# A diffusion backbone step: hT chunk 0 rebuilt on GpSimd, the conv taps run through, and the layer-norm work moved ahead among the value blocks

### Which function is being tuned?

```python
def combined_projection(h, w_in):
    u = h @ w_in
    conv_in = u[..., :2 * D_CONV]
    qkv = u[..., 2 * D_CONV:2 * D_CONV + 3 * D_ATTN].reshape(B, T, 3, N_HEADS_NA, HEAD_DIM)
    gates = jax.nn.sigmoid(u[..., 2 * D_CONV + 3 * D_ATTN:])
...
def conformer_conv_branch(u, dw_w, dw_b, ln_g, ln_b, w_pw):
    val, gate = jnp.split(u, 2, axis=-1)
    v = val * jax.nn.sigmoid(gate)
    v = lax.conv_general_dilated(v, dw_w[:, None, :], ...) + dw_b   # 31 taps, 512 channels
    v = jax.nn.silu(layer_norm(v, ln_g, ln_b))
    return v @ w_pw
...
    hid = (jax.nn.silu(jnp.einsum('becd,edf->becf', xe, w_gate))
           * jnp.einsum('becd,edf->becf', xe, w_up))
    ye = jnp.einsum('becf,efd->becd', hid, w_down) * g[..., None]
```

### What was edited?

GpSimd adds chunk 0 of hT as soon as the last step of the projection has used it. VectorE runs the 31 taps of the last channel tile without a break, signals the end of the convolution, and then adds chunks 1 and 2. TensorE's waits for hT go by the new signals. The modulation columns, the layer norm's sums and squares, the deviations and the Silu groups move ahead among the twenty blocks. ScalarE's `ada_rows` stands ahead of its wait for hT. In the first expert `sample(0, 0)` now comes after `prompt(0, 2)` and `prompt(0, 3)`, as in the other experts, and VectorE does `weight_rest(0, 0)` before `xe_rest(0)`.

```diff
@@ -585,6 +585,11 @@
                     ks = slice(4 * half, 4 * half + 4)
                     nc.gpsimd.tensor_tensor(gw_down[j % 2][:, ks, :], ws[j % 2][:, ks, :], g_hi_at(j)[:, ks, :].bitcast(F32),
                                             ALU.subtract).then_inc(wl_ok, 1)
+            pool.wait_ge(u_ready, 44)
+            for c in range(KD):
+                nc.gpsimd.tensor_tensor(hT[:, c, 0:512], g_up[c][:, 0, 0:512].bitcast(F32), g_down[c][:, 0:512].bitcast(F32),
+                                        ALU.add).then_inc(pool_sum, 1)
+
             pool.wait_ge(conv_done, 1)
             pool.wait_ge(qk_free, 16)
             def bias_rows(hp, h):
@@ -636,11 +641,11 @@
             pool.wait_ge(x1_ok, 18)
             pool.wait_ge(o6_done, 19)
             nc.gpsimd.tensor_tensor(mt6[:, 0:2, :], mt6[:, 0:2, :], g1row[:, 4:6, :], ALU.mult).then_inc(pool_sum, 1)
-            pool.wait_ge(pool_sum, 1)
+            pool.wait_ge(pool_sum, 8 + 1)
             nc.gpsimd.tensor_tensor(x1[:, 9, 0:512].rearrange("p (a n) -> p a n", a=2), x1[:, 9, 0:512].rearrange("p (a n) -> p a n", a=2), mt6[:, 0:2, :], ALU.add).then_inc(x1_ok, 1)
             pool.wait_ge(o6_done, 20)
             nc.gpsimd.tensor_tensor(mt6[:, 2:4, :], mt6[:, 2:4, :], g1row[:, 6:8, :], ALU.mult).then_inc(pool_sum, 1)
-            pool.wait_ge(pool_sum, 2)
+            pool.wait_ge(pool_sum, 8 + 2)
             nc.gpsimd.tensor_tensor(x1[:, 9, 512:1024].rearrange("p (a n) -> p a n", a=2), x1[:, 9, 512:1024].rearrange("p (a n) -> p a n", a=2), mt6[:, 2:4, :], ALU.add).then_inc(x1_ok, 1)
 
             pool.wait_ge(xhat_out, 16 * NT)
@@ -899,14 +904,14 @@
             pe.wait_ge(qk_free, 15)
             for n in range(20):
                 jj, t = divmod(n, NT)
-                if n == 5:
+                if n == 2:
                     ada_pair(7, (0, 1))
-                if n == 7:
+                if n == 4:
                     ada_turns(7, (0, 1))
-                if n == 9:
+                if n == 6:
                     channel_sums()
-                if 11 <= n <= 13:
-                    channel_squares(n - 11)
+                if n in (8, 10, 12):
+                    channel_squares((n - 8) // 2)
                 if n in (13, 14):
                     turn_new_keys(n - 13)
                 if 14 <= n <= 17:
@@ -921,8 +926,10 @@
                 if n >= 4:
                     pe.wait_ge(v_done, n - 1 if n > 5 else n - 3)
                 for k in range(KD):
-                    if n in (0, 4, 8) and k == 0:
-                        pe.wait_ge(h_dve, 20 + 2 * n)
+                    if n == 0:
+                        pe.wait_ge(pool_sum, k + 1)
+                    if n in (4, 8) and k == 0:
+                        pe.wait_ge(h_dve, 20 if n == 4 else 28)
                     last = mm(bank[V_BANK[n]][:, 0:256], hT[:, k, P * t:P * t + P], ws[jj][:, k, :], k == 0, k == KD - 1)
                 last.then_inc(v_ready, 1)
 
@@ -1151,14 +1158,11 @@
             def expert(e, last_one):
 
                 for c in range(NCH):
-                    if e == c == 0:
-                        sample(e, c)
                     if c % 2 == 0:
                         for n in (c + 2, c + 3):
                             if n < NCH or not last_one:
                                 prompt(*ahead(e, n))
-                    if e or c:
-                        sample(e, c)
+                    sample(e, c)
                     if 1 <= c <= NG8:
                         turn_hid(e, c - 1)
                     en, cn = ahead(e, c + 2)
@@ -1330,7 +1334,9 @@
                     if tc == 0 and 1 <= j <= 6:
                         for part in range(2):
                             gw_hi(j + 1, part)
-            act.wait_ge(h_dve, 36)
+            ada_rows(7, (0, 1))
+            act.wait_ge(pool_sum, 8)
+            act.wait_ge(h_dve, 28)
 
             def value_rows(n):
 
@@ -1396,28 +1402,26 @@
 
             for n in range(20):
                 value_rows(n)
-                if n == 4:
-                    ada_rows(7, (0, 1))
-                if n == 6:
+                if n == 1:
                     ada_columns(7, (0, 1))
                 if n == 3:
                     for j in range(KC):
                         last = A_(kT[:, j, :], k_new[j], ACT.Copy)
                     last.then_inc(qk_free, 1)
-                if n == 8:
+                if n == 5:
                     act.wait_ge(qk_free, 16)
                     squares(0)
                     squares(1)
-                if 10 <= n <= 12:
-                    deviation(n - 10)
-                if n == 10:
+                if n in (7, 9, 11):
+                    deviation((n - 7) // 2)
+                if n == 7:
                     squares(2)
                 if n in (13, 14):
                     new_keys(n - 13)
                 if 14 <= n <= 17:
                     cached_keys(n - 14)
-                if 16 <= n <= 18:
-                    swish(n - 16)
+                if 15 <= n <= 17:
+                    swish(n - 15)
                 if n == 18:
                     act.wait_ge(state_out, 16)
                     exponentials(0)
@@ -1827,21 +1831,15 @@
             gated_unit(3, 2)
             taps(1, 27, TAPS)
             taps(2, 0, TAPS)
-            def whole(tc):
-
+            taps(3, 0, TAPS)
+            dve.wait_ge(chain, steps[0])
+            V_.memset(marks[:, 4:5], 0.0).then_inc(conv_done, 1)
+            for tc in (1, 2):
                 t0, n = TOK[tc]
                 dve.wait_ge(u_ready, 42 + 2 * tc + 2)
                 for c in range(KD):
                     V_.tensor_tensor(hT[:, c, t0:t0 + n], g_up[c][:, 0, t0:t0 + n].bitcast(F32), g_down[c][:, t0:t0 + n].bitcast(F32),
                                      ALU.add).then_inc(h_dve, 1)
-            taps(3, 0, 13)
-            whole(0)
-            taps(3, 13, 19)
-            whole(1)
-            whole(2)
-            taps(3, 19, TAPS)
-            dve.wait_ge(chain, steps[0])
-            V_.memset(marks[:, 4:5], 0.0).then_inc(conv_done, 1)
 
 
             for tc, (t0, n) in enumerate(TOK):
@@ -2218,8 +2216,8 @@
 
             gather_column(0)
             prompt_rows(0)
+            weight_rest(0, 0)
             xe_rest(0)
-            weight_rest(0, 0)
             prompt_hid(0, 0)
             prompt_hid(0, 1)
             for e in range(NE - 1):
```

### What did one profiled run look like?

How to read it: one execution, slowest core, us unless ns; L and a number is a source line. 1 busy time by engine, 2 the same in 40 slices (tenths; PEclk the granted TensorE clock), 3 DMA queues, 4 the chain that set the end, 5 groups by cost and what they waited for, 6 DMA issues and landing times.

```text
span 2731.1 us, 50488 instructions
## 1 busy us (share of the span) xinstructions
PE 2606.7 (95%) x22107; PEld 2070.5 (76%) x22107; DVE 1776.8 (65%) x2129; ACT 1315.1 (48%) x1911; POOL 239.3 (9%) x194
## 2 busy tenths in 40 slices
PE   5999999999999999779999999999999999999994
PEld 4888866666878887567788778777877877787783
DVE  5699847776343354757667767767767767767664
ACT  5111145555232232456556556555555556556554
POOL 0122012210000000001011001101100110111000
PEclk9999999999999999889999999999999999999997
DMA  8431311001333651668889888879988987988884
GB/s 265 155 93 32 81 48 27 15 24 47 93 93 93 183 172 61 213 206 281 281 279 294 271 279 291 280 265 298 295 259 286 297 269 270 297 273 281 281 268 172
DMA packets 457509, 543.82 MB, mean 199 GB/s; under 512 B 26304, under 2 KB 409387, under 8 KB 457290
## 3 DMA queue, kind: packets, MB, share of 16 engines
q1 hardware_dynamic: 449610, 519.60, 58.3%
q0 software_dynamic: 7680, 20.98, 3.5%
HBM read 513.27 MB, written 27.28 MB: 198 GB/s over the span
## 4 chain that ended last, share of the span: by engine, by line
PE 90%; DVE 3%; ACT 2%; SPq 1%; issue 1%; DMA 1%; POOL 0%; DVEq 0%; POOLq 0%; ACTq 0%
PE bank L683 86%; PE bank L686 4%; SPq L404 1%; DVE arena L1889 1%; ACT arena L1377 1%; DVE arena L1899 0%; DVE arena L2235 0%; DMA arena<-in_w_ada 0%; ACT arena L1381 0%; DMA arena<-in_w_attn_o 0%; DMA arena<-xhat,arena 0%; DVE slot_lo L2165 0%; DVE arena L1896 0%; DMA yacc<-arena 0%; ACT arena L1365 0%
## 5 line engine op out<-in xcount | busy, mean ns | idle before, releaser
L2165 DVE TENSOR_TENSOR slot_lo<-slot,e_hi 128x2048 fp32r<-128x2048 f32 x256 | 579.3, 2289 | 165.2 <-ACT e_hi L1596 163.9
L1596 ACT ACTIVATE e_hi<-slot 128x2048 fp32r<-128x2048 f32 x256 | 481.4, 1917 | 0.0
L683 PE MATMUL bank<-e_hi,xe_hi 128*128 128x512 f32 x1024 | 418.2, 408 | 1.5 <-DVE slot_lo L2165 1.4
L683 PE MATMUL bank<-e_hi,xe_lo 128*128 128x512 f32 x1024 | 404.7, 395 | 0.0
L683 PE MATMUL bank<-slot_lo,xe_hi 128*128 128x512 f32 x1024 | 400.3, 391 | 0.0
L683 PE MATMUL bank<-arena 128*64 128x128 f32 (+9 forms) x2724 | 358.8, 362 | 19.5 <-ACT arena L1377 5.1
L683 PE MATMUL bank<-slot,arena 128*32 128x128 f32 (+1 forms) x10240 | 362.8, 296 | 3.4 <-DVE arena L2149 2.0
L2169 DVE TENSOR_TENSOR slot_lo<-slot,e_hi 128x2048 fp32r<-128x2048 f32 x128 | 288.8, 2288 | 77.9 <-ACT e_hi L1598 77.9
L683 PEld LDWEIGHTS bank<-slot,arena 128*32 128x32 f32 x10240 | 283.9, 110 | 70.6 <-issue 32.2
L683 PEld LDWEIGHTS bank<-arena 128*64 128x64 f32 (+3 forms) x2724 | 245.1, 156 | 104.2 <-issue 43.6
L686 PE MATMUL bank<-arena 128*128 128x128 f32 (+3 forms) x1415 | 204.2, 277 | 54.0 <-DVE arena L1712 12.7
(11 more groups left out here) (244 smaller groups left out, 3622.7 us busy)
## 6 DMA issues: line engine op xcount, KB each, us to landing
slot<-in_w_gate_e SPq DMA_DIRECT2D x128, 1024.0 KB, 5.8
slot<-in_w_up_e SPq DMA_DIRECT2D x128, 1024.0 KB, 9.3
slot<-in_w_down_e SPq DMA_DIRECT2D x128, 1024.0 KB, 6.9
arena<-in_w_in SPq DMA_DIRECT2D x68, 512.0 KB, 5.2
arena<-in_w_ada SPq DMA_DIRECT2D x48, 512.0 KB, 7.4
arena<-in_w_conv_pw SPq DMA_DIRECT2D x24, 256.0 KB, 5.6
arena<-in_w_attn_o SPq DMA_DIRECT2D x24, 256.0 KB, 5.4
yacc<-arena SPq DMA_DIRECT2D x10, 512.0 KB, 2.6
```

The lines of the kernel that those rows point to most:

```text
L683: return nc.tensor.matmul(out, lhsT, rhs, start=start, stop=stop)
L1596: A_(halves(e_hi[c % 2])[:, :, rows4, :], halves(slot[q])[:, :, rows4, :], ACT.Copy).then_inc(ehi_ok, 1)
L2165: V_.tensor_tensor(halves(slot_lo[q])[:, :, rows4, :], halves(slot[q])[:, :, rows4, :], halves(e_hi[c % 2])[:, :, rows4, :].bitcast(F32), ...
```

### How fast was the old version?

| | before |
|---|---|
| median of 3 runs | 2732.86 us |
| profiled execution, its own time | 2732.86 us |
| its span | 2731.1 us |
| granted TensorE clock, mean | 0.981 of full speed |
| TensorE busy | 2606.7 us (95%) |
| VectorE busy | 1776.8 us (65%) |
| ScalarE busy | 1315.1 us (48%) |
| GpSimd busy | 239.3 us (9%) |
| chain that ended last: TensorE, lines 683 and 686 | 86% and 4% |

### Faster or slower?

Run time went up by 0.56%.

The changed kernel took 2746.3 us (median of 5 runs, 2744.97 to 2752.39) against 2732.86 us before: a ratio of 1.0056, 95% interval 1.0045 to 1.0068. The two medians differ by 13.4 us; the ratio, which rests on all 14 executions of the changed kernel and 5 of the kernel before, amounts to about 15 us. It is slower by 13 to 15 us. The profiled execution took 2745.83 us and its span is 2744.0 us, 12.9 us longer than that of before. The busy time of TensorE hardly moved (2606.2 us against 2606.7 us), so the time is waiting.

The account below looks back on a forecast made before the run. The prediction took TensorE to bound the span. Value stage 15, half clock 3, tail minus 5 and first expert 2 summed to +15 us, shaded to +13, giving 2746 us, range 2735 to 2754.

Parts of the forecast that it names:

- The value stage loses about 15 us: Value projection: taps end near 327, ScalarE's first copy and block 4 come near 335 instead of 316.9; about 15 us net.
- GpSimd works some 12.5 us on its eight adds: Rebuild of hT's chunk 0 beside VectorE's last taps: eight adds at half of 3.1 us each, some 12.5 us.
- costs the taps 0.65 us for each of those: VectorE's last channel tile: taps lose about 0.65 us per GpSimd microsecond, about 8 us, so they end near 327.
- The wait may bring the half clock, 3 us: TensorE at value block 4: the wait may bring the half clock seen after the 3.41 us wait at 402.5; plus 3 us.
- The tail gives back 5 us: Tail of the value stage: earlier last Silu group removes most of the 3.41 us wait and its slow restart; minus 5 us.
- The first expert loses 2 us: First expert: TensorE waits some 3.5 us at 1182.6 behind VectorE's weight remainder, gives up a later 1.4 us wait; plus 2.
- The sum of +15 us, shaded to +13: Whole kernel: 15 + 3 - 5 + 2 = +15 us, shaded to +13, giving 2746 us; chance of slower 0.78.

### Why was the prediction right in its sum, and where its terms missed?

The main cause is that VectorE now rebuilds chunks 1 and 2 of hT behind all 31 taps, while ScalarE, which frees the PSUM banks for TensorE, still waits for the whole rebuild before its first value copy. That copy moved from 311.98 to 332.77 us of the span, TensorE stood idle for 9.62 us ahead of value block 4, the first that needs a bank freed, and the changed kernel took 2746.3 us against 2732.86. With this order alone put into the kernel before, it took 2748.34 us against 2731.03 us beside it (ratio 1.0065, interval 1.0051 to 1.0079), no less than the whole change; GpSimd's adds alone gave a ratio of 0.9998 and the moved layer-norm work alone 1.0003.

- *The value stage loses about 15 us because block 4 waits for the rebuild and the first copy (forecast near 335 us).* Right: the copy began at 332.77 and block 4 at 333.21. Block 4 came 32.0 us after block 0 instead of some 14 (302.77 to the copy of block 3 at 316.86), and about 3 us of modulation matmuls already lay ahead of it: 15 us.
- *GpSimd works some 12.5 us on its eight adds and costs the taps 0.65 us for each of those.* Both factors missed, and their product held by luck. The adds took 18.99 us: beside the taps one took 2.57 us, not half of the 3.1 us of an add twice as wide. Thirty taps took 60.00 us; undisturbed, at 19.39 us for twelve, they take 48.5, and 4.05 us of the 11.5 us excess belong to the older GpSimd work of 6.17 us ahead of them (23.44 less 19.39). That leaves 7.5 us in 18.99 us, or 0.39 per GpSimd microsecond, against the forecast 8 us. What carried over was the loss by element: 4.05 us for 2 x 1024 columns and 7.5 us for 8 x 512 are both near 1.9 ns a column, in the two stretches that there are.
- *The wait may bring the half clock, 3 us.* It did, and cost about 1.9 us: TensorE's granted clock was 0.50 of full speed from 333.2 to 336.0 us, and the copy of block 5 began 9.12 us after the start of block 4, where 7.2 would do at the full clock.
- *The tail gives back 5 us.* About right: the two waits there shrank from 2.06 and 3.41 us to 1.73 and 1.45, and the restart at full clock (1.99 us for eight matmuls instead of 3.79) saved another 2.3 us up to the next run of matmuls. With the layer-norm work alone moved ahead the two waits shrank alike, to 1.74 and 1.46 us.
- *The first expert loses 2 us, waiting 3.5 us for the prompt products.* Right: 3.50 us, and 2.20 us net. With the first expert of the changed kernel put back to its former order, its stretch from the first prompt product took 82.54 us instead of 84.75.
- *Not in the forecast:* the last modulation matmuls, moved ahead to block 2, wait 1.65 and 1.89 us for their weights. In the changed kernel this is hidden, because TensorE would have waited at block 4 in any case; with the layer-norm placement alone such waits took 3.1 us of what the tail gave back.
- *The sum of +15 us, shaded to +13 because the loss beside GpSimd rested on one stretch.* The sum was the better figure, and the shading met the medians' 13.4 us by luck. The loss came out near its forecast (7.5 us against 8), so the reason for shading didn't hold. From value block 0 on the changed kernel lost 14.5 us; the 12.9 us of the whole span are less only because its block 0 began 1.54 us earlier, a start that lies ahead of what the change did and varied from 301.0 to 302.8 us over the eight kernels traced.

One step of the understanding failed later. With the rebuild of chunks 1 and 2 put back between the taps, the changed kernel was expected to fall to 2735 us; it fell to 2740.76 us. VectorE's work ends near 333 us in either order, and the sums of the layer norm, asked for three blocks earlier than before, then waited 3.93 us for the last tap, with half clock behind it. Put alone into the kernel before, neither GpSimd's adds (taps end at 333.07 us, sums needed later) nor the earlier sums (taps end at 330.5 us, a wait of 1.39 us) cost anything that the times show; together they made that wait. So a part of the loss has two causes in parallel, and undoing the order alone gives back only about 6 us. How that kernel's excess of about 10 us divides among this wait, the waits for modulation weights, the half clock and the first expert was read from the trace and not tried apart.

Nor was it tried to let ScalarE copy the first blocks before the whole rebuild is done. Block 4 also needs chunk 1, whole at about 330.0 us by an estimate (the last tap's end at 325.1 and 4.9 us of adds), so that alone could have given block 4 some 3 us at most.

### What carries over to other kernels?

Before an engine's work is reordered, list everything that waits for each piece of it, and the time at which the waiting engine gets there: here a chain of VectorE that ends at 331 to 333 us cost nothing as long as its end was asked for at about 336, and 17 us once its last piece, done at 330, was what ScalarE needed at 312. A wait that stands ahead of a copy loop is a wait of TensorE too, as soon as its PSUM banks are used up. Moving work to GpSimd didn't take it off VectorE's time here: moving 4.9 us of adds cost the taps beside them 7.5 us.

### What did the runs show of the hardware?

Taps on VectorE (two SBUF inputs) and adds on GpSimd mostly took turns. Durations of one instruction (min, median, max in ns): the taps of the changed kernel beside GpSimd's eight adds, the taps behind them, those eight adds, and, from the kernel before, a GpSimd add of two tensors of the same 128x512 in the attention stage:

```profile
L1807 DVE SCALAR_TENSOR_TENSOR arena<-arena x9: 1583/2493/2668, 282.1 to 301.5; 128x1310 f32<-128x1310 f32 x9
...
L1807 DVE SCALAR_TENSOR_TENSOR arena<-arena x14: 1582/1583/2476, 301.5 to 323.5; 128x1310 f32<-128x1310 f32 x14
...
L590 POOL TENSOR_TENSOR arena<-g_up,h_down x8: 1306/2569/2584, 283.7 to 300.1; 128x512 f32<-128x512 f32 x8
```

```profile
L602 POOL TENSOR_TENSOR arena<-arena x4: 1269/1272/1274, 346.6 to 557.1; 128x512 f32<-128x512 f32 x4
```

A tap grew from 1.58 to 2.49 us and an add from 1.27 to 2.57 us: each pair of a tap and an add took about 2.5 us, a little less than both one after the other (2.85 us). The Trainium skill, "SBUF — State Buffer", § Who interferes with whom, says that a VectorE instruction with two SBUF inputs contends with a GpSimd instruction that reads SBUF, over an exclusive lock. The trace agrees as far as the turns go; the 0.91 us that a tap lost is less than the 1.27 us of the add, so not all of the add kept it waiting here.
